# Expert stage in chunks of 32 rows with four column groups instead of 64 rows with two

## The edit

A chunk is 32 rows instead of 64, and a tile of gathered rows holds four chunks instead of two. The gate product of a chunk is split into two column groups of 256 columns, the up product likewise, and the down product into four of 256. ScalarE and VectorE now handle a chunk's values in two pieces of 32x256 each. The PSUM and hidden buffers alternate by the chunk's parity. The tables of the plan are resized. There is still one tile of gathered rows and one of results, and the weight buffers are as they were.

```diff
-CHUNK = 64
+CHUNK = 32
+PER_TILE = P // CHUNK
 CUTS = TOK // CHUNK
 
-MAX_PAIRS = ((2 * TOK + N_EXP * (CHUNK - 1)) // CHUNK + 2) // 2
-MAX_CHUNKS = 2 * MAX_PAIRS
+MAX_TILES = ((2 * TOK + N_EXP * (CHUNK - 1)) // CHUNK + PER_TILE) // PER_TILE
+MAX_CHUNKS = PER_TILE * MAX_TILES
...
-        HALF = [slice(0, CHUNK), slice(CHUNK, P)]
+        HALF = [slice(0, 64), slice(64, P)]
+        PART = [slice(q * CHUNK, (q + 1) * CHUNK) for q in range(PER_TILE)]
+        W_GU, W_Y = 2 * D_FF // PER_TILE, D // PER_TILE
...
-                for hf in range(2):
-                    counted(pool, Q[f"ya_done{hf}"], i + 2)
-                    counted(pool, Q[f"yd_done{hf}"], i + 2)
+                for side in range(2):
+                    counted(pool, Q[f"ya_done{side}"], i * 2 + 3)
+                    counted(pool, Q[f"yd_done{side}"], i * 2 + 3)
                 pool.indirect_dma_start(
                     out=y_rows[l], out_offset=bass.IndirectOffsetOnAxis(ap=sidx, axis=0),
                     in_=yb, in_offset=None, bounds_check=2 * TOK - 1, oob_is_err=False).then_inc(Q["y_out"], 16)
...
             def turned(i):
 
                 act.wait_ge(Q["tr_full"], i + 1)
+                act.wait_ge(Q["gu_full"], i * PER_TILE + 1)
                 act.activation(xgT[:, 0:4, :], ps[:, B_TR, :].rearrange("p (k s) -> p k s", k=4), ACT.Copy).then_inc(Q["xa_done"], 1)
 
-            def swish(i, hf):
-
-                act.wait_ge(Q["gu_full"], i * 2 + (hf + 2))
-                act.activation(sg[HALF[hf], :], ps[HALF[1 - hf], B_GU + hf, :], ACT.Silu).then_inc(Q["silu_done"], 1)
-
-            def hidden(i, hf):
-                act.wait_ge(Q["ht_full"], i * 2 + (hf + 1))
-                act.activation(hidT[:, hf, :, :], ps[:, B_HT + hf, 0:KF * CHUNK].rearrange("p (j s) -> p j s", j=KF), ACT.Copy).then_inc(Q["ht_read"], 1)
-
-            def result(i, hf):
-                act.wait_ge(Q["y_full"], i * 2 + (hf + 2))
+            def swish(i, q):
+
+                act.wait_ge(Q["gu_full"], i * PER_TILE + (q + 2))
+                for n in range(2):
+                    act.activation(sg[PART[q], n * W_GU:(n + 1) * W_GU], ps[PART[n], B_GU + q % 2, 0:W_GU], ACT.Silu).then_inc(Q["silu_done"], 1)
+
+            def hidden(i, q):
+                act.wait_ge(Q["ht_full"], i * PER_TILE + (q + 1))
+                act.activation(hidT[:, q % 2, :, :], ps[:, B_HT + q % 2, 0:KF * CHUNK].rearrange("p (j s) -> p j s", j=KF), ACT.Copy).then_inc(Q["ht_read"], 1)
+
+            def result(i, q):
+                act.wait_ge(Q["y_full"], i * PER_TILE + (q + 2))
                 act.wait_ge(Q["yb_open"], i + 1)
-                act.activation(yb[HALF[hf], 0:512], ps[HALF[hf], B_Y + hf, :], ACT.Copy).then_inc(Q[f"ya_done{hf}"], 1)
+                for n in range(2):
+                    ins = act.activation(yb[PART[q], n * W_Y:(n + 1) * W_Y], ps[PART[n], B_Y + q % 2, 0:W_Y], ACT.Copy)
+                ins.then_inc(Q[f"ya_done{q % 2}"], 1)
 
...
             with act.Fori(1, last) as i:
-                swish(i, 1)
+                for q in (1, 2):
+                    swish(i, q)
+                    hidden(i, q)
+                    result(i, q - 1)
+                swish(i, 3)
                 turned(i + 1)
-                result(i, 0)
-                hidden(i, 1)
+                hidden(i, 3)
+                result(i, 2)
                 swish(i + 1, 0)
-                result(i, 1)
                 hidden(i + 1, 0)
-            swish(last, 1)
-            result(last, 0)
-            hidden(last, 1)
-            result(last, 1)
+                result(i, 3)
+            for q in (1, 2, 3):
+                swish(last, q)
+                hidden(last, q)
+                result(last, q - 1)
+            result(last, 3)
 
...
 
-            def hidden(i, hf):
-
-                dve.wait_ge(Q["silu_done"], i * 2 + (hf + 1))
+            def hidden(i, q):
+
                 dve.wait_ge(Q["tab_in"], 16)
-                dve.scalar_tensor_tensor(hid[HALF[hf], :], sg[HALF[hf], :], tabf[HALF[hf], bass.ds(i, 1), 2],
-                                         ps[HALF[hf], B_GU + hf, :], ALU.mult, ALU.mult).then_inc(Q[f"hid_done{hf}"], 1)
-
-            def result(i, hf):
-                dve.wait_ge(Q["y_full"], i * 2 + (hf + 2))
+                for n in range(2):
+                    dve.wait_ge(Q["silu_done"], i * (2 * PER_TILE) + (2 * q + n))
+                    cols = slice(n * W_GU, (n + 1) * W_GU)
+                    ins = dve.scalar_tensor_tensor(hid[PART[q], cols], sg[PART[q], cols], tabf[PART[q], bass.ds(i, 1), 2],
+                                                   ps[PART[2 + n], B_GU + q % 2, 0:W_GU], ALU.mult, ALU.mult)
+                ins.then_inc(Q[f"hid_done{q % 2}"], 1)
+
+            def result(i, q):
+                dve.wait_ge(Q["y_full"], i * PER_TILE + (q + 2))
                 dve.wait_ge(Q["yb_open"], i + 1)
-                dve.tensor_copy(yb[HALF[hf], 512:1024], ps[HALF[1 - hf], B_Y + hf, :]).then_inc(Q[f"yd_done{hf}"], 1)
+                for n in (2, 3):
+                    ins = dve.tensor_copy(yb[PART[q], n * W_Y:(n + 1) * W_Y], ps[PART[n], B_Y + q % 2, 0:W_Y])
+                ins.then_inc(Q[f"yd_done{q % 2}"], 1)
 
...
-            def gate_up(i, hf, expert):
+            def gate_up(i, q, expert):
 
                 some, nth = expert
                 pe.wait_ge(Q["xa_done"], i + 1)
                 pe.wait_ge(Q["xd_done"], i + 1)
-                pe.wait_ge(Q[f"hid_done{hf}"], i + 1)
+                pe.wait_ge(Q[f"hid_done{q % 2}"], i * 2 + (q // 2 + 1))
 
                 def products(n):
                     pe.wait_ge(gu_landed[l][n], nth * 32 + 32)
                     for k in range(KD):
-                        for j in range(2):
-                            ins = pe.matmul(ps[HALF[hf if j else 1 - hf], B_GU + hf, :], xgT[:, k, HALF[hf]],
-                                            e_slot(3 * n + j)[:, k * D_FF:(k + 1) * D_FF], start=k == 0, stop=k == KD - 1)
+                        for part in range(PER_TILE):
+                            c0 = k * D_FF + part % 2 * W_GU
+                            ins = pe.matmul(ps[PART[part], B_GU + q % 2, 0:W_GU], xgT[:, k, PART[q]],
+                                            e_slot(3 * n + part // 2)[:, c0:c0 + W_GU], start=k == 0, stop=k == KD - 1)
                     ins.then_inc(Q["gu_full"], 1)
 
                 by_set(some, products)
 
-            def turn_hidden(i, hf):
-                pe.wait_ge(Q[f"hid_done{hf}"], i + 2)
+            def turn_hidden(i, q):
+                pe.wait_ge(Q[f"hid_done{q % 2}"], i * 2 + (q // 2 + 2))
                 pe.sem_inc(S["pe_met"], 1)
                 for j in range(KF):
-                    ins = pe.transpose(ps[:, B_HT + hf, j * CHUNK:(j + 1) * CHUNK], hid[HALF[hf], j * P:j * P + P], ident[HALF[hf], HALF[hf]])
+                    ins = pe.transpose(ps[:, B_HT + q % 2, j * CHUNK:(j + 1) * CHUNK], hid[PART[q], j * P:j * P + P], ident[PART[q], PART[q]])
                 ins.then_inc(Q["ht_full"], 1)
 
-            def down(i, hf, expert):
+            def down(i, q, expert):
 
                 some, nth = expert
-                pe.wait_ge(Q["ht_read"], i * 2 + (hf + 1))
-                pe.wait_ge(Q[f"ya_done{hf}"], i + 1)
-                pe.wait_ge(Q[f"yd_done{hf}"], i + 1)
+                pe.wait_ge(Q["ht_read"], i * PER_TILE + (q + 1))
+                pe.wait_ge(Q[f"ya_done{q % 2}"], i * 2 + (q // 2 + 1))
+                pe.wait_ge(Q[f"yd_done{q % 2}"], i * 2 + (q // 2 + 1))
 
                 def products(s):
                     pe.wait_ge(dn_landed[l][s], nth * 16 + 16)
                     for j in range(KF):
-                        for n in range(2):
-                            ins = pe.matmul(ps[HALF[1 - hf if n else hf], B_Y + hf, :], hidT[:, hf, j, :],
-                                            e_slot(3 * s + 2)[:, j * D + n * 512:j * D + n * 512 + 512], start=j == 0, stop=j == KF - 1)
+                        for part in range(PER_TILE):
+                            c0 = j * D + part * W_Y
+                            ins = pe.matmul(ps[PART[part], B_Y + q % 2, 0:W_Y], hidT[:, q % 2, j, :],
+                                            e_slot(3 * s + 2)[:, c0:c0 + W_Y], start=j == 0, stop=j == KF - 1)
                     ins.then_inc(Q["y_full"], 1)
 
                 by_set(some, products)
...
             pe.sem_inc(Q["ht_full"], 1)
             turn_rows(0)
             last = last_pair(pe, l)
-            _, second, third = experts_of(0)
-            gate_up(0, 1, second)
+            e = experts_of(0)
+            gate_up(0, 1, e[1])
+            turn_hidden(0, 1)
+            gate_up(0, 2, e[2])
+            down(0, 1, e[1])
+            turn_hidden(0, 2)
             turn_rows(1)
-            turn_hidden(0, 1)
-            gate_up(1, 0, third)
-            down(0, 1, second)
+            gate_up(0, 3, e[3])
+            down(0, 2, e[2])
+            turn_hidden(0, 3)
+            gate_up(1, 0, e[4])
```

(166 more changed lines are left out.)

## The computation

```python
D_MODEL, D_FF, N_EXPERTS, TOP_K = 1024, 512, 16, 2
def _moe(x, w_router, b_router, wg, wu, wd):
    xt = x.reshape(-1, D_MODEL)                                   # 320 rows
    probs = jax.nn.softmax((xt @ w_router).astype(F32), axis=-1)
    ...                                                           # best group, top 2 experts in it
    gates = jnp.sum(jax.nn.one_hot(e_idx, N_EXPERTS, dtype=F32) * w[..., None], axis=1)
    y = jnp.zeros_like(xt)
    for e in range(N_EXPERTS):
        hid = jax.nn.silu(xt @ wg[e]) * (xt @ wu[e])
        y = y + gates[:, e:e + 1] * (hid @ wd[e])
    return y.reshape(x.shape)
```

## The kernel as it stood

| | |
|---|---|
| profiled execution | 1231.35 us, span 1229.3 us |
| TensorE matmul busy | 1041.1 us (85%) |
| TensorE weight load / VectorE / ScalarE / GpSimd busy | 487.4 / 425.8 / 183.6 / 146.7 us |
| DMA | 325.03 MB, mean 264 GB/s |
| chain that ended last | PE 66%, DMA 19%, DVE 8% |
| gate and up products (L1736), 768 + 448 records | 179.2 + 103.0 us busy |
| down products (L1760), 384 + 224 records | 87.1 + 50.8 us busy |
| gating of a chunk on VectorE (L1344) | x38, mean 747 ns |
| scatter of a tile's results (L728) | x20 |

### Profiler output for the unedited kernel

How to read it: one execution, slowest core, us unless ns; L and a number is a source line. 1 busy time by engine, 2 the same in 40 slices (tenths; PEclk the granted TensorE clock), 3 DMA queues, 4 the chain that set the end, 5 groups by cost and what they waited for, 6 DMA issues and landing times.

```text
span 1229.3 us, 13787 instructions
## 1 busy us (share of the span) xinstructions
PE 1041.1 (85%) x4580; PEld 487.4 (40%) x4581; DVE 425.8 (35%) x959; ACT 183.6 (15%) x374; POOL 146.7 (12%) x254
## 2 busy tenths in 40 slices
PE   5999879459998999479999999998991899899880
PEld 4644544423332333154554655544451333333320
DVE  1998644621111111343524434351235111111116
ACT  1013340111111111111211112110010111111110
POOL 1012100120110010011303122020002101100100
PEclk9999889569998999779999999998985999999995
DMA  9713372928999999872837628269331689999934
GB/s 333 278 53 118 104 283 108 380 76 325 418 422 421 421 423 391 284 257 102 301 127 257 239 91 337 69 237 386 156 150 69 248 325 422 421 422 423 422 145 132
DMA packets 81935, 325.03 MB, mean 264 GB/s; under 512 B 8679, under 2 KB 17575, under 8 KB 73557
## 3 DMA queue, kind: packets, MB, share of 16 engines
q1 hardware_dynamic: 59469, 259.69, 53.7%
q0 software_dynamic: 16800, 47.96, 10.8%
q10 hardware_dynamic: 5616, 16.71, 4.1%
HBM read 301.04 MB, written 35.23 MB: 274 GB/s over the span
## 4 chain that ended last, share of the span: by engine, by line
PE 66%; DMA 19%; DVE 8%; issue 2%; SPq 2%; ACT 2%; POOL 1%; ACTq 0%; POOLq 0%; DVEq 0%
PE ps L1821 15%; PE ps L1736 14%; DMA scratch<-in_w_e_up_dram 9%; PE ps L1760 6%; DMA ring<-in_w_e_down_dram 6%; PE ps L2175 5%; PE ps L2076 5%; PE ps L1867 4%; PE ps L1859 2%; PE ps L2030 2%; SPq L554 2%; PE ps L2097 1%; DMA ring<-in_w_in_a_dram 1%; PE ps L2086 1%; PE ps L1679 1%
## 5 line engine op out<-in xcount | busy, mean ns | idle before, releaser
L1736 PE MATMUL ps<-ring,scratch 128*64 128x512 f32 x768 | 179.2, 621 | 17.2 <-DMA ring<-in_w_e_up_dram 11.2
L1821 PE MATMUL ps<-xT,ring 128*128 128x320 f32 x640 | 180.2, 441 | 1.5 <-ACT xT L861 0.8
L1821 PEld LDWEIGHTS ps<-xT,ring 128*128 128x128 f32 x640 | 122.5, 193 | 59.9 <-issue 12.0
L1344 DVE SCALAR_TENSOR_TENSOR scratch<-scratch,ps 64x512 f32<-64x512 f32 x38 | 28.4, 747 | 323.7 <-ACT scratch L887 323.7
L1736 PE MATMUL ps<-scratch 128*64 128x512 f32 x448 | 103.0, 614 | 10.8 <-DMA scratch<-in_w_e_up_dram 9.5
L1736 PEld LDWEIGHTS ps<-ring,scratch 128*64 128x64 f32 x768 | 55.8, 143 | 122.5 <-issue 109.9
L1760 PE MATMUL ps<-ring,scratch 128*64 128x512 f32 x384 | 87.1, 595 | 6.9 <-DMA ring<-in_w_e_down_dram 5.2
L1439 DVE SCALAR_TENSOR_TENSOR scratch<-scratch 128x256 f32<-128x256 f32 x240 | 74.8, 389 | 0.4 <-DVE scratch L1420 0.2
L887 ACT ACTIVATE scratch<-ps 64x512 f32<-64x512 f32 x38 | 22.4, 590 | 284.7 <-PE ps L1736 284.7
L1736 PEld LDWEIGHTS ps<-scratch 128*64 128x64 f32 x448 | 32.2, 141 | 70.8 <-issue 60.2
L2175 PE MATMUL ps<-ring,scratch 128*128 128x512 f32 x128 | 58.2, 617 | 0.8 <-issue 0.8
(11 more groups left out here) (342 smaller groups left out, 1044.6 us busy)
## 6 DMA issues: line engine op xcount, KB each, us to landing
ring<-in_w_e_gate_dram SPq DMA_DIRECT2D x22, 2048.0 KB, 19.8
ring<-in_w_e_up_dram SPq DMA_DIRECT2D x22, 2048.0 KB, 25.0
ring<-in_w_e_down_dram SPq DMA_DIRECT2D x22, 2048.0 KB, 29.4
scratch<-in_w_e_gate_dram SPq DMA_DIRECT2D x10, 2048.0 KB, 23.2
scratch<-in_w_e_up_dram SPq DMA_DIRECT2D x10, 2048.0 KB, 28.0
scratch<-in_w_e_down_dram SPq DMA_DIRECT2D x10, 2048.0 KB, 34.2
ring<-in_w_in_c_dram SPq DMA_DIRECT2D x8, 2048.0 KB, 11.9
ring<-in_w_in_a_dram SPq DMA_DIRECT2D x5, 2048.0 KB, 21.6
```

Of the source, the lines that this page charges most:

```text
L1344: dve.scalar_tensor_tensor(hid[HALF[hf], :], sg[HALF[hf], :], tabf[HALF[hf], bass.ds(i, 1), 2], ps[HALF[hf], B_GU + hf, :], ALU.mult, ALU. ...
L1736: ins = pe.matmul(ps[HALF[hf if j else 1 - hf], B_GU + hf, :], xgT[:, k, HALF[hf]], e_slot(3 * n + j)[:, k * D_FF:(k + 1) * D_FF], start=k ...
L1821: ins = pe.matmul(bank(j)[:, 0:TOK], w[:, k, k0:k0 + P], xT[:, k, :], start=k == 0, stop=k == KD - 1)
```

## Measured

Change in run time: +25.8%.

The changed kernel takes 1554.85 us (median of 4, 1541.09 to 1559.4) against 1232.88 us: a ratio of 1.2585, 95% interval 1.2553 to 1.2617. It is 322 us slower.

The account below looks back on a forecast made before the run. Nearly level TensorE and weight stream bound each expert stage, with the stream setting the end after the change. Stream savings of 10 us a layer, less padding and stalls, were taken as 4: 1231.8 - 8 = 1224 us, range 1200 to 1256.

Parts of the forecast that it names:

- 256-column records ... are not held back by issue: Expert products: 256-column records, estimated at 0.055 us each, were claimed not limited by issue, judging by 128-column records at 0.04.
- 0.7 us of waits and transposes: Each 32-row chunk: allowance added to 3.6 and 1.9 us of products, giving about 6.3 us per chunk.
- forecast gain of 15 to 40 us a layer on TensorE: Expert stage: 27 or 31 narrow chunks would take 170 to 195 us per layer against some 210 before.
- The weight stream as the new limit: Expert stage's end: once TensorE gains, loading the unchanged expert weights was to set the end of each layer.
- The stall on the one result buffer: Tile boundaries: a 10.3 us scatter, no longer covered by a 6.3 us chunk, stalls 5 us, mostly while weights are awaited.
- The 8 us of gain: Whole kernel: 4 us taken off per layer, 8 in all, from 1231.8 us.
- 10 us a layer saved in the stream: Weight stream: removing its early idle time, (1 - 330/422) of some 45 us, saves 10 us per layer.
- 1.5 padding chunks of 6.3 us: Layer's end: up to three padding chunks run behind the last weights, 6.3 us each, about 1.5 expected.
- the way to the slow side: Both layers: 31 chunks, three padding last, scatter stalls on the path; 230 us against 210, about 1255 total; slower given 0.36.

## Afterwards

### Why the prediction was wrong

**The main cause: TensorE's loop no longer stays in its instruction memory and is fetched again in every pass.** The change doubles the products per chunk and the chunks per pass, and each product is written out for three weight sets: an estimated 2469 instructions in the loop instead of 671. TensorE's idle time with no releaser but issue rose from 5 to 322 us, and the time by 322 us. The instruction queue moved 187 packets of 16 KB instead of 32: 155 more over the twelve passes of the loop (six a layer), 13 a pass. Two kernels with the same narrow products on the same data, once written three times and once one time, took 1506.6 us (one run) and 1241.3 us: 265 us for the code alone. The kernel before, with nothing added but products that never run, took 1721.0 us at an estimated 2615 instructions in the loop (206 packets more over 16 passes, again 13 a pass) and 1281.5 us at 1655 (19 packets more).

The Trainium skill, "Runtime: NRT & Kernel Launch", section "Instruction fetch mechanics", gives TensorE 128 KiB or 2048 instructions, refilled in blocks of 16 KiB, and says that a taken branch to code outside the current window of two pages waits for a DMA fetch. The size of the packets (3.06 MB / 187) and the step between 1655 and 2469 agree with the size that it gives; no run here finds the exact place of the step. A window of two such pages is not what the runs show for TensorE: the loop of 1655 instructions, over six pages long, jumped back to its head in each pass without a hole of 1 us.

**How much of the 322 us this is.** The 265 us are for 58 chunks, since the pair's second layer got other rows; the changed kernel runs 62. At the same cost per chunk that is an estimated 284 us (265 / 58 x 62). The rest, some 38 us, is what narrow chunks cost by themselves: with the products written once the kernel took 9 us more than the kernel before with four chunks less, and four chunks at 7.8 us are an estimated 31 us more.

**The failed step: "256-column records ... are not held back by issue".** The prediction took the rate of narrow products from straight-line code and asked only whether the engine can take them that fast. It can: the four groups ran together, and a chunk's products took 3.66 and 1.93 us where the prediction had 3.6 and 1.9. What it never counted is how many instructions the loop holds; the wait for them stood at nothing in its sum, and in the pair above it is 236 us of TensorE's issue idle (304.6 us written three times, 68.7 us written once). No row of the profile before warns of this (issue was 2% of the chain); the program does.

**The losses add up.** In the two expert stages issue idle is +317 us; some 64 us of such idle also stay when the products are written once (68.7 against 5), and those are mostly the holes ahead of narrow batches told below, not fetches (39 packets). Busy time of the products went from 420 to 445 us although the same products at full clock would need 62 x (3.66 + 1.93) = 347 us: after long holes TensorE starts at the lower of its two clocks (granted 0.50, 1.2 GHz, in the idle stretch from 352 to 371 us), and 3.66 us become 5.0 to 6.5. The mean granted clock was 0.70 in the window 360 to 390 us, and 0.89 to 1.00 in such windows of the kernel before, in both expert stages up to their ends. Transposes of hidden values add 10 us. The waits for weights, 26 us before, are gone. 317 + 25 + 10 - 26 = 326, against 325 between the two profiled spans.

**A chunk of 32 rows was also mis-sized: 7.8 us, not 6.3.** The prediction had 0.7 us of waits and transposes in a chunk; they took 2.2. With the products written once and almost no weight stream, four chunks took 31.25 us: 5.6 us of products each, holes of 0.4 to 2.3 us ahead of gate and up, and one batch in most passes, behind the longest of these holes, that took 4.9 to 5.4 us in place of 3.66 (mean granted clock 0.68 in the one at 300.05 us). The holes stand where the program reads the expert codes and tests for the weight set. That this work takes the time of the holes, and that 7.09 us of queued products covered it before, is argued, not tested. The changed kernel ran all 31 slots in both layers. 31 x 7.8 = 242 us against some 19 x 11.5 = 218 us before (one tile of two chunks took 22.9 us). So the forecast gain of 15 to 40 us a layer on TensorE is a loss, even with code fetch out of the way.

**The weight stream as the new limit** was half right. Without the code fetches it adds 23 us (1241.3 us, against 1218.4 in one run with a sixteenth of the weight loads), and TensorE waited 32 us for weights, near the 26 us of the kernel before. In the changed kernel as it is TensorE waits for no weights at all.

**The stall on the one result buffer** was put at 5 us at each tile boundary. With the products written once ScalarE waited 10.0 us and VectorE 18.2 us for the buffer to come free, in both layers together and at most 4.7 us at once, and no wait of TensorE was put down to it.

**Two of the sums don't give what they were used for.** The 8 us of gain are a choice: 10 us a layer saved in the stream less 1.5 padding chunks of 6.3 us leaves half a microsecond, before any stall. And the way to the slow side, 230 us a layer instead of 210, gives 1231.8 + 40 = 1272 us and not 1255, outside the range stated. Neither would have reached 1555.

### What to carry to other kernels

Before widening a loop on TensorE, count the instructions of its body, all branches included: an f32 product is four, and each alternative that a branch chooses from counts in full. Loops of an estimated 671 and 1655 instructions ran without holes of code fetch from their second pass on; one of 2469 was fetched anew in every pass. When "issue" grows on an engine and the instruction queue's packets grow with it, look at the size of the code and not at the operations; when products get shorter, fixed time between the batches that was hidden until then can come into sight. Where the products of each branch differ only in the buffer that they read, written once they took 265 us less here. That run read its operand from a fixed place, though: a kernel that chooses the buffer at run time was not measured.

### What the runs showed of the hardware

The cost of a code fetch depends on what else the DMA engines carry. With 176 packets in both, the kernel with its products written three times took 1506.6 us with the full weight stream and 1366.0 us with a sixteenth of it; written once, 1241.3 and 1218.4 us. So the fetches cost 265 us beside the full stream and 148 us beside the small one. All but the 1241.3 us are single runs.

In the changed kernel the longest hole, 19.25 us, lay where the DMA engines were 93% busy and moved 383 GB/s; in the quiet end of layer 1, at 6%, a hole was at most 3.4 us. Three weight loads of 2 MB each had been asked for from 346.97 us on, and the hole ended as the engines fell quiet (4% busy from 371.4 to 373 us). It looks as if the fetch stood in line behind these loads, but that isn't shown: the holes that end at 480.8 and 1236.0 us end with the engines still 100% busy.

Code that is only jumped over costs too, when it is new: 49 us for the loop of an estimated 1655 instructions, with all long holes ahead of the loop, in its first pass and behind it.
